# An encoder block on one core: attention rows through transposes, the multiply on GpSimd, and filler transposes ahead of waits

## The edit

The block of `ot` is turned by a plain transpose, which leaves high and low halves side by side in 128 columns each. VectorE copies the high halves to `yo` and adds the low halves there; GpSimd multiplies by the reciprocal denominators in place, and the store waits for GpSimd. The same is done in both attentions. Besides, `spin` writes transposes of the identity into a bank that nobody reads at that time, at nine places at or near the boundaries of stages.

```diff
+def spin(pe, bank, ident, n):
+    for _ in range(n):
+        pe.transpose(bank[:, 0:P], ident[:, :], ident[:, :])
...
 (output projection, start of TensorE's part)
+            spin(pe, prod[0], ident, 60)
             transposes(0)
+            spin(pe, prod[0], ident, 16)
...
 (mix: SyncE, TensorE, GpSimd, VectorE)
-                sp.wait_ge(out_done, i + 1)
+                sp.wait_ge(scaled_out, i + 1)
...
-                    last = pe.matmul(op[:, j * DH:(j + 1) * DH], ot[:, j * P:(j + 1) * P], stack_eye[:, :], start=True, stop=True)
+                    last = pe.transpose(op[:, j * P:(j + 1) * P], ot[:, j * P:(j + 1) * P], ident[:, :])
                 last.then_inc(out_ready, 1)
 
+            spin(pe, score[1], ident, 16)
             pe.wait_ge(gain_in, 48)
...
+            def divide(i):
+                if not 0 <= i < N:
+                    return
+                pool.wait_ge(out_done, i + 1)
+                pool.wait_ge(rden_ready, i + 1)
+                out = yo[:, i % YR, :].rearrange("p (j d) -> p j d", j=GA)
+                pool.tensor_tensor(out, out, rden[:, i, :].unsqueeze(2).to_broadcast([P, GA, DH]), ALU.mult).then_inc(scaled_out, 1)
+
             of_rows(0)
             of_rows(1)
             for t in range(T):
                 of_latents(t)
                 of_rows(t + 2)
+                divide(2 * (t - 1) - 1)
+                divide(2 * (t - 1))
+            for i in range(N - 3, N):
+                divide(i)
...
-                dve.wait_ge(rden_ready, i + 1)
                 if i >= YR:
                     dve.wait_ge(stored[i % YR], 16 * (i // YR))
-                dve.tensor_tensor(yo[:, i % YR, :].rearrange("p (j d) -> p j d", j=GA),
-                                  op[:, 0:GA * DH].rearrange("p (j d) -> p j d", j=GA),
-                                  rden[:, i, :].unsqueeze(2).to_broadcast([P, GA, DH]), ALU.mult).then_inc(out_done, 1)
+                out = yo[:, i % YR, :].rearrange("p (j d) -> p j d", j=GA)
+                both = op[:, :].rearrange("p (j a d) -> p j a d", j=GA, a=2)
+                dve.tensor_copy(out, both[:, :, 0, :]).then_inc(copied, 1)
+                dve.wait_ge(copied, i + 1)
+                dve.tensor_tensor(out, out, both[:, :, 1, :], ALU.add).then_inc(out_done, 1)
...
 (latent attention: the same four parts; besides:)
+            spin(pe, outp, ident, 8)
             latent_columns(0)
             latent_columns(1)
+            spin(pe, outp, ident, 45)
             pe.wait_ge(w_lo_ready, 3)
...
             rows_out(PAIRS - 1, NG - 1, PAIRS * T)
+            spin(pe, score[0], ident, 25)
...
+            def turn(i, first=False):
+                if not first:
+                    divide(i - 1, 2)
                 values_lo(i, 1)
+                if not first:
+                    divide(i - 1, 3)
                 for t in range(T):
                     rotate(i + 1, t)
+                    if t == 4:
+                        divide(i, 0)
+                divide(i, 1)
                 values_lo(i + 1, 0)
...
 (router, end of TensorE's part)
+            spin(pe, colp, ident, 20)
...
 (experts, start and end of TensorE's part)
+            spin(pe, gp, ident, 50)
             columns(0)
+            spin(pe, gp, ident, 15)
             gate(0, first=True)
...
             down(NE - 1, units=GATE, turn=NE)
+            spin(pe, gp, ident, 60)
```

More of the change, by code:

```diff
@@ L458, in mix_stage @@
                                            "prod_free", "sq_ready", "rstd_ready", "lsq_ready")])
+        copied, scaled_out = sems(nc, ctx, "mx_copied", "mx_scaled_out")
         v_hi, v_lo, newton, scaled = sems(nc, ctx, "mx_v_hi", "mx_v_lo", "mx_newton", "mx_scaled")
@@ L1085, in latent_attention @@
                                            "lat_lo_ready", "w_hi_ready", "w_lo_ready", "k_products", "k_rotated")])
+        copied, scaled_out = sems(nc, ctx, "la_copied", "la_scaled_out")
         block = ctx.enter_context(nc.Block())
@@ L1115, in _ @@
             with sp.Fori(0, PAIRS) as i:
-                sp.wait_ge(out_done, i * NG + NG)
+                sp.wait_ge(scaled_out, i * NG + NG)
                 sp.dma_start(y[:, bass.ds(i * (2 * DV) + HA * DH, 2 * DV)].rearrange("(t p) d -> p t d", p=P),
@@ L1195, in rows_out @@
                 for j in range(G4):
-                    done = pe.matmul(outp[:, j * DV:(j + 1) * DV], ot[:, j * P:(j + 1) * P], stack_eye[:, :], start=True, stop=True)
+                    done = pe.transpose(outp[:, j * P:(j + 1) * P], ot[:, j * P:(j + 1) * P], ident[:, :])
                 done.then_inc(out_ready, 1)
@@ L1399, in _, with divide @@
                 rotate(0, t)
+            def divide(i, g):
+                h, first_tile = g // (NG // 2), G4 * (g % (NG // 2))
+                pool.wait_ge(out_done, i * NG + g + 1)
+                out = yo[:, first_tile:first_tile + G4, h, :]
+                pool.tensor_tensor(out, out, rden[:, G4 * g:G4 * (g + 1)].unsqueeze(2).to_broadcast([P, G4, DV]),
+                                   ALU.mult).then_inc(scaled_out, 1)
             values_lo(0, 0)
-            with pool.Fori(0, PAIRS - 1) as i:
+            def turn(i, first=False):
+                if not first:
+                    divide(i - 1, 2)
                 values_lo(i, 1)
+                if not first:
+                    divide(i - 1, 3)
                 for t in range(T):
                     rotate(i + 1, t)
+                    if t == 4:
+                        divide(i, 0)
+                divide(i, 1)
                 values_lo(i + 1, 0)
+            turn(0, first=True)
+            with pool.Fori(1, PAIRS - 1) as i:
+                turn(i)
+            divide(PAIRS - 2, 2)
             values_lo(PAIRS - 1, 1)
+            divide(PAIRS - 2, 3)
+            for g in range(NG):
+                divide(PAIRS - 1, g)
         @block.vector
@@ L1431, in rows_done @@
                 group = slice(G4 * g, G4 * (g + 1))
+                if g == 0 and not (isinstance(i, int) and i == 0):
+                    dve.wait_ge(scaled_out, i * NG)
                 dve.wait_ge(p_ready, i * NQ + G4 * (g + 1))
@@ L1437, in rows_done @@
                     dve.wait_ge(yo_free, i + 1)
-                dve.tensor_tensor(yo[:, first_tile:first_tile + G4, h, :], outp[:, 0:G4 * DV].rearrange("p (j d) -> p j d", j=G4),
-                                  rden[:, group].unsqueeze(2).to_broadcast([P, G4, DV]), ALU.mult).then_inc(out_done, 1)
+                out = yo[:, first_tile:first_tile + G4, h, :]
+                both = outp[:, :].rearrange("p (j a d) -> p j a d", j=G4, a=2)
+                dve.tensor_copy(out, both[:, :, 0, :]).then_inc(copied, 1)
+                dve.wait_ge(copied, i * NG + g + 1)
+                dve.tensor_tensor(out, out, both[:, :, 1, :], ALU.add).then_inc(out_done, 1)
             done = [0]
```

## What the kernel has to compute

```python
h = rms_norm(x, norm_mix_g[i])
z = h @ w_in[i]
...
ya = window_gqa(qa, ka, va, sink[i], rel_bias)
yb = mla(c_q, c_kv, k_rope, positions, g_cq[i], g_ckv[i], w_uq[i], w_ukv[i])
y = jnp.concatenate([rms_norm(ya, g_out_a[i]), rms_norm(yb, g_out_b[i])], axis=-1)
x = x + y @ w_out[i]
h = rms_norm(x, norm_ffn_g[i])
x = x + ec_moe(h, w_router[i], w_e_gate[i], w_e_up[i], w_e_down[i])
gate = jax.nn.sigmoid(rms_norm(x, norm_ple_g[i]) @ w_ple_gate[i])
x = x + gate * (p[i] @ w_ple_proj[i])
```

## The kernel as it stood

| what | value |
|---|---|
| time, median of 3 (lowest to highest) | 1186.06 us (1184.97 to 1190.98) |
| the profiled execution: its time, its span | 1194.21 us, 1192.5 us |
| mean granted TensorE clock | 0.931 |
| busy in the span: PE, DVE, ACT, POOL | 88%, 61%, 60%, 18% |
| steady windowed attention, 60 to 180 us: granted clock, PE busy in 15 us | 1.00, 14.88 to 15.00 us |
| steady latent attention, 300 to 525 us: granted clock, PE busy in 15 us | 1.00, 14.56 to 15.00 us |
| DVE busy in 15 us, 60 to 180 us and 300 to 525 us | 7.40 to 8.80 us, 8.76 to 12.17 us |
| clock in 225 to 240 us (the end of mix, the start of the latent stage) | 0.50 |
| PE's wait before the first projection of the latent stage, which starts at 243.50 us | 6.4 us |
| PE's wait before the output projection's first transpose | 15.3 us |
| PE's wait before the experts' first transpose, which starts at 759.46 us | 13.1 us |
| PE's wait before the last stage's first transpose, which starts at 1085.04 us | 15.3 us |
| first instruction of SyncE in the last stage | 1081.90 us |
| a GpSimd multiply of 128 by 256 float32 (in the latent stage) | 0.74 us |

### One profiled run, no edit

How to read it: one execution, slowest core, us unless ns; L and a number is a source line. 1 busy time by engine, 2 the same in 40 slices (tenths; PEclk the granted TensorE clock), 3 DMA queues, 4 the chain that set the end, 5 groups by cost and what they waited for, 6 DMA issues and landing times. The chain is left out here.

```text
span 1192.5 us, 15834 instructions
## 1 busy us (share of the span) xinstructions
PE 1044.4 (88%) x5483; PEld 875.3 (73%) x5483; DVE 732.3 (61%) x1159; ACT 713.5 (60%) x1237; POOL 214.5 (18%) x544
## 2 busy tenths in 40 slices
PE   7999997668999999993999857489999999875997
PEld 5898896456878888872878645378888877764885
DVE  5355555347676777763444358168988887863454
ACT  7566656257776777754422225257887867773575
POOL 3633442040202111000000036002212111110000
PEclk9999999679999999995989959699999999996999
DMA  8201100100000000007442259659999999986222
GB/s 286 93 27 32 32 10 10 35 29 1 1 1 19 1 18 1 18 1 264 162 141 94 84 210 404 214 210 349 382 368 364 384 367 381 367 300 212 88 71 89
DMA packets 78937, 182.38 MB, mean 153 GB/s; under 512 B 7902, under 2 KB 18153, under 8 KB 78866
## 3 DMA queue, kind: packets, MB, share of 16 engines
q1 hardware_dynamic: 71648, 160.39, 36.6%
q0 software_dynamic: 4608, 16.78, 5.5%
q10 hardware_dynamic: 2610, 4.30, 1.0%
HBM read 152.07 MB, written 31.47 MB: 154 GB/s over the span
## 5 line engine op out<-in xcount | busy, mean ns | idle before, releaser
L2135 DVE TENSOR_TENSOR ex_w_lo<-ex_raw,ex_w_hi 128x2048 fp32r<-128x2048 f32 x91 | 205.2, 2287 | 43.9 <-ACT ex_w_hi L2060 43.9
L2060 ACT ACTIVATE ex_w_hi<-ex_raw 128x2048 fp32r<-128x2048 f32 x91 | 171.2, 1912 | 40.1 <-DMA ex_raw<-in_w_e_up_dram 15.3
L1290 ACT ACTIVATE la_pt_hi<-la_turned 128x512 fp32r<-128x512 f32 x128 | 70.9, 596 | 49.6 <-PE la_turned L1172 48.7
L1426 DVE TENSOR_TENSOR la_pt_lo<-la_turned,la_pt_hi 128x512 fp32r<-128x512 f32 x128 | 82.5, 685 | 27.8 <-ACT la_pt_hi L1290 27.2
L1418 DVE TENSOR_REDUCE la_mx<-la_score 128x1 f32<-128x1024 f32 x64 | 77.7, 1214 | 4.2 <-PE la_score L1163 4.2
L1282 ACT ACTIVATE la_probs<-la_score,la_nm 128x1024 f32<-128x1024 f32 x64 | 71.6, 1118 | 8.1 <-DVE la_nm L1420 8.0
L1172 PE MATMUL la_turned<-ident,la_probs 128*128 128x128 f32 x512 | 70.6, 277 | 5.3 <-DVE la_qk_lo L1413 3.2
L1172 PEld LDWEIGHTS la_turned<-ident,la_probs 128*128 128x128 f32 x512 | 59.3, 144 | 17.3 <-DVE la_qk_lo L1413 6.7
L559 PE MATMUL mx_prod<-mx_w_hi,mx_xT_hi 128*128 128x512 f32 (+2 forms) x192 | 69.9, 364 | 0.0
L1970 POOL DMA_INDIRECT x_acc<-ex_o,tokens x16 | 39.3, 2454 | 165.1 <-ACT ex_o L2080 165.1
L560 PE MATMUL mx_prod<-mx_w_lo,mx_xT_hi 128*128 128x512 f32 (+2 forms) x192 | 66.7, 347 | 0.0
(11 more groups left out here) (324 smaller groups left out, 2888.0 us busy)
## 6 DMA issues: line engine op xcount, KB each, us to landing
ex_raw<-in_w_e_gate_dram SPq DMA_DIRECT2D x32, 1024.0 KB, 18.1
ex_raw<-in_w_e_up_dram SPq DMA_DIRECT2D x32, 1024.0 KB, 17.6
ex_raw<-in_w_e_down_dram SPq DMA_DIRECT2D x32, 1024.0 KB, 16.0
mx_rows<-in_x_dram SPq DMA_DIRECT2D x8, 512.0 KB, 3.9
oq_rows<-y SPq DMA_DIRECT2D x8, 512.0 KB, 6.2
oq_w_raw<-in_w_out_dram SPq DMA_DIRECT2D x16, 256.0 KB, 9.4
op_res<-in_x_dram SPq DMA_DIRECT2D x8, 512.0 KB, 4.6
x_acc<-op_xo SPq DMA_DIRECT2D x8, 512.0 KB, 2.8
```

The costliest lines, as they stand in the source:

```text
L1290: act.activation(pt_hi[:, g % 2, 4 * b:4 * b + 4, j * P:(j + 1) * P], bank(u, b, last)[:, :].rearrange("p (k q) -> p k q", k=4), ACT.Copy) ...
L1426: dve.tensor_tensor(here(pt_lo), bank(u, b, last)[:, :].rearrange("p (k q) -> p k q", k=4), view32(here(pt_hi)), ALU.subtract).then_inc(lo ...
L2060: act.activation(w_hi[:, u, :], slots.raw(u, e), ACT.Copy).then_inc(hi_ready[u], 1)
L2135: dve.tensor_tensor(w_lo[:, u, :], slots.raw(u, e), view32(w_hi[:, u, :]), ALU.subtract).then_inc(lo_ready[u], 1)
```

## On the chip

The edit hardly moved the run time (-0.3%).

In 20 runs each the change took 1186.38 us (1184.03 to 1190.32) and the kernel before 1189.46 us (1184.97 to 1193.91). The ratio is 0.997, 95% interval 0.996 to 0.998: about 3 us less, a quarter of the 11 us that were forecast. The two profiled executions lie at opposite ends (1194.21 us before, the fastest of all with 1184.03 us after), so their spans differ by 10 us and their stages may not be summed into an account of the median. Within a stage they compare well, where both run at full clock.

The account below looks back on a forecast made before the run. TensorE was taken to bound both attention stages in their steady part. Shorter turns -11, windowed stage +3, stage ends +2.4 and spins -6 summed to about -11 us: 1175 us, range 1165 to 1186 us.

Parts of the forecast that it names:

- The shorter turn on TensorE: Both attention stages, steady part: four transposes replace eight product records, saving about 0.44 us in some 26 blocks, 11 us at most.
- In the latent stage the bank is asked for a step later, and the gain should stand: Latent attention: VectorE's copy and add, some 0.45 us more than one multiply, would take back none of the transposes' gain.
- strongest way to the other side: Second VectorE step delays maxima and low halves 0.5 us in 32 blocks, spins outlast waits; ends near 1189 us, chance 0.23.
- The windowed stage: Windowed attention: VectorE's later end delays the next product into the bank every other block, taking back about 3 us.
- The stages' ends: Ends of both attention stages: GpSimd's multiply and the second VectorE step add about 1.2 us each before the last store.
- The spins: Stage boundaries: raised clock saves about 6 us together, up to 3 at output projection, about 2 each at latent stage and experts.

## Review

### Why the prediction missed

**Main cause.** The change came out 3.1 us faster and not 11 us, because the attention rows (the turn of each block, which is the value product of four tiles, and the work behind it) gave back all that they saved, within what can be measured, and the spins gave about 3 us and not 6. With the rows part alone, without spins, the kernel took 1190.38 us beside 1190.66 us before. The two halves of that zero were run apart. With the transposes and a single VectorE multiply (the low halves left out) it took 1179.43 us, 11.2 us less than before. With the old product and the new copy, second step and GpSimd multiply it took 1198.35 us, 7.7 us more. From 1179.43 us to 1190.38 us, the added work on VectorE and GpSimd costs 11 us on top of the transposes. Of the 8 us by which the forecast fell short, about 5 lie in the rows, where the forecast had a net gain of 5.6 us, and about 3 in the spins.

**The shorter turn on TensorE: right.** The prediction had 0.44 us for each of 26 blocks, 11 us. Measured were 0.38 to 0.46 us a block in the latent stage, and 11.2 us in the whole kernel with that part alone.

**"In the latent stage the bank is asked for a step later, and the gain should stand": this step failed.** That is, the prediction took VectorE's second step in the latent stage to cost nothing, because nobody waits for the bank that the rows are read from. In the steady part nobody does, but the next instruction in VectorE's own queue is the next tile's maximum, and behind it stand the exponential, the low halves and a bank that TensorE waits for. That wait grew from 0.36 to 0.81 us at one block; after another, TensorE waits 0.41 us for the exponential where it had not waited. Over the latent stage, from the first block's read to the last one's, the transposes alone saved 6.2 us (224.69 to 218.46 us). VectorE's second step, with the GpSimd multiply behind it, took back 4.8 us of it (to 223.23 us): it costs in 10 of the 15 intervals from one block's read to the next, and there hardly anything is left of the gain. The other 5 are those in which TensorE also projects the next pair of heads. The prediction's strongest way to the other side named exactly this delay of maxima, but priced it at 0.5 us in every one of 32 blocks, and only as part of a rival that ends within half a percent of the kernel before, to which it gave 0.23. A hint stood in VectorE's idle time ahead of its multiply in the trace of before: 0.44 us at one block, 2.79 us at another. The averages (VectorE busy 76% of 32 us between blocks 1 and 3, TensorE 98%) seemed to say that only TensorE bounds the loop; in ten of fifteen intervals both do, one after the other.

**The windowed stage: right.** A loss of about 3 us against a gain of 5 us was forecast for its steady part. Over eleven block intervals it came 2.16 us sooner (130.71 to 128.55 us), 0.34 us per tile: one block gains, the other waits for VectorE's add.

**The stages' ends: right.** Forecast 1.2 us each; from the last bank read to the next stage's first instruction it became 1.13 us longer in the windowed stage (3.65 to 4.78 us) and 1.48 us in the latent one (4.98 to 6.46 us).

**The spins: right in kind, sized too high.** 6 us were forecast. With the spins alone the kernel took 1186.71 us, 2.6 us less than before (interval 0.7 to 4.5 us); the full change gained 3.1 us on the kernel before and the rows part alone 0.3 us, each against its own runs of the kernel before. At the output projection the 3 us forecast came: the first product starts 12.38 us after the stage's start, where the four kernels without spins have 14.0 to 15.3 us, and the 60th after 28.87 us, where they have 31.8 to 32.5 us. About 0.9 us of this is the eight transposes at full clock (1.04 against 1.97 us), and up to 2 us is that the rows were ready sooner, because VectorE no longer waited for the transfer of a gain (0.7 to 2.0 us, one execution of each kernel). No run shows that the spins have a part in that, so some of this hit may be luck. The other places gave less. At the experts the 50 spins outlast the wait: the first transpose starts 8.11 us after the stage's first instruction and not 6.27 us, the first product 11.52 us and not 10.61 us, though at full clock. From the first to the last expert product the kernels with spins took 302.6 and 301.7 us and those without 305.6 to 306.9 us, but from stage start to stage start it is 328.6 and 326.7 us beside 328.2 to 329.8 us, so most of that did not reach the stage's end. At the last stage the spins end before the barrier, TensorE idles 10.81 us, and its first eight transposes take 1.97 us as before. The prediction expected about 4 us of idling there, and at most 1 us of gain. In the latent stage, from its first instruction to the first block's read, the profiled executions took 78.61 us before and 78.41 us after, where about 2 us had been forecast; one execution each can't fix so small a difference (the spins alone: 77.7 us; the three others without spins: 78.1 to 79.9 us).

**What stays open.** Whether the spins also gain in the latent stage and the experts, since the lead at the output projection is already as large as their whole measured gain. Why VectorE's second step is free in five intervals: the projections fit, and were not moved. GpSimd's multiply was not tried alone. The windowed stage's serial end, from block 11 to 15, took 35.2 us in the profiled execution after, 37.4 us with the rows alone, 37.1 us with the spins alone and 37.8 us before, with half-clock stretches in different places each time; what shifts these was not tried.

### What to carry to other kernels

Work moved from a bound engine to a less busy one was free here only in part of the loop. Look at what stands behind the added instruction in the receiver's queue, who waits for that, and whether the bound engine has other work in the meantime, block by block; the busy share doesn't tell, and the idle time ahead of the instruction is a hint only. When two engines take turns in a loop, a cut on one and an equal addition on the other can cancel, as in ten of fifteen intervals here, even if no one waits for the data that was touched. Count fillers that hold the clock against the shortest wait they may meet, and look for idle time behind them: here 60 of them were lost to the 10.8 us of idling that followed.

### What the runs showed of the hardware

- Transposes alone (of float32) raised TensorE's clock: with nothing else on the engine the granted clock went from 0.57 in the 4 us from 540 us to 1.00 in the next 4 us. The Trainium skill ("TensorE: Matmul & The Clock Gate", Part 4: PE-mode transpose) says that full rate doesn't engage for transpose-mode work. Here the measurement differs, and it decides.
- The clock was lost again over idle time. Windows of the kernel after around the end of the experts, where 60 spins ended at 1064.0 us (start and end of the window, length, busy time of PE, PEld, DVE, ACT, POOL, granted clock, DMA share, GB/s):

```profile
1062.00:1069.00 7.00, 2.04 (x19) 1.80 (x17) 4.87 (x4) 2.85 (x3) 1.00 (x1) 1.00 0.47 75
1069.00:1074.00 5.00, 0.00 (x0) 0.00 (x0) 0.09 (x2) 1.49 (x2) 0.00 (x0) 0.52 0.28 93
1074.00:1078.00 4.00, 2.59 (x10) 2.10 (x11) 1.21 (x2) 1.74 (x3) 0.00 (x0) 0.50 0.98 365
```

- A GpSimd multiply of 128 by 256 float32 took 0.61 us in place, beside the 0.74 us taken for it from another instruction of the same size. It lengthened no VectorE instruction visibly: a VectorE maximum took 1.22 us with the GpSimd multiply beside it (at 343.18 us) and 1.21 us without (at 341.11 us with the transposes and a single VectorE multiply).
- Stretches at half clock don't fall in the same places: the profiled execution of before has one at 0.51 from 615 to 622 us, in the midst of the output projection, that the one after lacks. One execution each is therefore a poor measure of a difference of 3 us: the two profiled ones differ by 10 us.
